# Gathering the first two expert blocks' rows inside the output stage of a hybrid decoder step

**Trace summary.** One profiled execution on the slowest core, in us unless ns is written; L12 is line 12 of the kernel. 1 busy time (PEld: TensorE's weight loads), 2 busy tenths in 40 slices (PEclk: granted clock), 3 DMA queues, 4 the chain that ended last, 5 costly groups with the idle time before them and its releaser, 6 DMA issues. The chain is left out here.

```text
span 2937.5 us, 47854 instructions
## 1 busy us (share of the span) xinstructions
PE 2730.8 (93%) x17669; PEld 1458.6 (50%) x17669; DVE 1979.8 (67%) x4072; ACT 835.8 (28%) x1765; POOL 377.5 (13%) x532
## 2 busy tenths in 40 slices
PE   8999999999999899997899869999999999999950
PEld 4555555555555488884454424444444444444420
DVE  5777667776677666665987666666665666566649
ACT  2222222222222265563443302122222222222222
POOL 1112111121111103341000000000000000000023
PEclk9999999999999999998999979999999999999975
DMA  8322232223332175647564559999999999999968
GB/s 310 134 83 82 100 124 104 82 82 100 117 111 82 49 214 166 198 145 242 190 220 159 205 203 403 411 415 410 415 409 413 409 412 414 410 409 413 406 233 347
DMA packets 192263, 722.00 MB, mean 246 GB/s; under 512 B 63008, under 2 KB 99888, under 8 KB 166576
## 3 DMA queue, kind: packets, MB, share of 16 engines
q1 hardware_dynamic: 161152, 610.19, 54.1%
q0 software_dynamic: 23568, 85.34, 8.5%
q10 hardware_dynamic: 7456, 25.37, 2.4%
HBM read 616.48 MB, written 171.47 MB: 268 GB/s over the span
## 5 line engine op out<-in xcount | busy, mean ns | idle before, releaser
L386 PE MATMUL z_ps<-w_in,xT 128*128 128x512 f32 x1792 | 790.4, 594 | 2.4 <-DMA w_in<-in_w_in_dram 2.4
L386 PEld LDWEIGHTS z_ps<-w_in,xT 128*128 128x128 f32 x1792 | 333.0, 191 | 380.0 <-issue 380.0
L2081 PE MATMUL a_ps<-w_gate,xT 128*64 128x512 f32 x1024 | 456.7, 599 | 3.4 <-DVE hidden L2181 2.8
L2081 PE MATMUL a_ps<-w_up,xT 128*64 128x512 f32 x1024 | 456.7, 599 | 0.0
L2165 DVE COPY hiddenT<-h_ps 128x384 f32<-128x384 f32 x64 | 35.7, 557 | 377.3 <-PE h_ps L2099 377.3
L2081 PEld LDWEIGHTS a_ps<-w_gate,xT 128*64 128x64 f32 x1024 | 135.8, 138 | 287.3 <-issue 286.3
L1413 PE MATMUL o_ps<-w_out,catT 128*128 128x512 f32 x512 | 232.1, 607 | 12.7 <-DMA catT<-scratch_catT 11.8
L2109 PE MATMUL ya_ps<-w_down,hiddenT 128*64 128x512 f32 x1024 | 235.5, 602 | 1.3 <-ACT y L2038 1.3
L2090 PE MATMUL b_ps<-w_gate,xT 128*32 128x256 f32 x2048 | 233.4, 380 | 0.0
L2090 PE MATMUL b_ps<-w_up,xT 128*32 128x256 f32 x2048 | 233.4, 380 | 0.0
L2177 DVE RECIPROCAL sig_a<-sig_a 64x512 f32<-64x512 f32 x64 | 214.1, 3345 | 2.2
(11 more groups left out here) (376 smaller groups left out, 4104.6 us busy)
## 6 DMA issues: line engine op xcount, KB each, us to landing
w_gate<-in_w_expert_gate_dram SPq DMA_DIRECT2D x64, 2048.0 KB, 9.1
w_up<-in_w_expert_up_dram SPq DMA_DIRECT2D x64, 2048.0 KB, 15.2
w_down<-in_w_expert_down_dram SPq DMA_DIRECT2D x64, 2048.0 KB, 16.0
scratch_y_slots<-y ACTq DMA_DIRECT2D x64, 384.0 KB, 10.4
scratch_y_slots<-blank POOLq DMA_DIRECT2D x6, 2688.0 KB, 15.2
w_in<-in_w_in_dram SPq DMA_DIRECT2D x7, 2048.0 KB, 18.0
scratch_att<-att_rows SPq DMA_DIRECT2D x48, 264.0 KB, 2.3
parts<-scratch_att SPq DMA_DIRECT2D x16, 792.0 KB, 5.8
```

The source lines that it names most:

```text
L386: last = nc.tensor.matmul(z_ps[(u + g) % 2][:], xT[:, u, t, :], w_in[:, t, Z_COLUMN[g]:Z_COLUMN[g] + 512], start=(t == 0), stop=(t == KT - 1))
L2081: last = nc.tensor.matmul(a_ps[k * WIDE:(k + 1) * WIDE, :], xT[:, u, c, 0:WIDE], w[:, u, c, :], start=(c == 0), stop=(c == KT - 1))
```

**Old kernel.**

| what | value |
|---|---|
| median of 3 runs | 2938.78 us (2938.59 to 2940.5) |
| the profiled execution's own time | 2939.26 us |
| its span | 2937.5 us |
| TensorE matmul busy | 2730.8 us, 93% |
| VectorE busy | 1979.8 us, 67% |
| ScalarE, GpSimd busy | 28%, 13% |
| DMA moved | 722.00 MB, 246 GB/s on average |
| `w_gate`, `w_up`, `w_down` loads, issue to landing | 64 each of 2 MB; median 9.1, 15.2, 16.0 us |
| last store to `hrows` issued | 1685.51 us |
| down weights of blocks 0 and 1 issued together | 1706.13 us |
| third gather (block 2) issued | 1727.95 us |
| gate weights of block 2 issued | 1733.15 us |

**Computes.**

```python
xp = xp + mixer_output(hg_o, zg, att_o, hg_norm_g[l], w_out[l], xp.dtype)
xp = xp + channel_mixer(rmsnorm(xp, norm_ffn_g[l]), w_route_group[l], w_route_expert[l],
                        w_expert_gate[l], w_expert_up[l], w_expert_down[l])
...
def hier_route(h, w_rg, w_re):        # top-1 group of 8, then top-2 of its 8 experts
    lg = hf @ w_rg.astype(jnp.float32)
    _, gi = lax.top_k(lg, 1)
    ...
    tv, ti = lax.top_k(jax.nn.softmax(le, axis=-1), TOP_K_INNER)
    return gi * EXPERTS_PER_GROUP + ti, gates
...
    xb = h[slot_tok].reshape(nblk, blk, D)
    def run(args):
        xs, e = args
        return (jax.nn.silu(xs @ w_g[e]) * (xs @ w_u[e])) @ w_d[e]
    # results scattered back, weighted by the gates; one final rmsnorm
```

**Modification.** The tiles `index` and `rows`, and the gathers' semaphores `rows_in`, are now made outside both stages, so that the output stage can use them. On VectorE, the drain of the turned table moves from behind the counting of the blocks to ahead of most of it, and a copy of the first two columns of `token_of` into `index` follows. GpSimd, at the end of its program of the output stage, waits for the stored rows and for that copy, and issues the gathers of blocks 0 and 1. In the expert stage the two gathers and the two index copies are gone; what counted them is counted by stand-ins.

```diff
@@ project_out_and_route
+        still, pool_carrier = sb("still4", [1, 1]), sb("pool_carrier4", [1, 1])
+        still_ready, first_indexed = sem("still_ready4"), sem("first_indexed4")
...
             pool.wait_ge(stored, 32)
+            nc.gpsimd.memset(still[:], 0.0).then_inc(still_ready, 1)
+            for u in range(2):
+                pool.wait_ge(h_stored[u], 16 * (TILES // 2 + 1 - u))
+            pool.wait_ge(first_indexed, 1)
+            for u in range(2):
+                pool.wait_ge(still_ready, u + 1)
+                nc.gpsimd.tensor_tensor(pool_carrier[:], still[:], still[:], ALU.add).then_inc(still_ready, 1)
+                pool.indirect_dma_start(out=E["rows"][u][:], out_offset=None, in_=S["hrows"],
+                                        in_offset=bass.IndirectOffsetOnAxis(ap=E["index"][:, u:u + 1], axis=0))\
+                    .then_inc(E["rows_in"][u], 16)
...
             dve.wait_ge(counted, 1)
             chain(nc.vector.tensor_scalar(count[:], count_ps, -1.0, 0.0, ALU.add, ALU.max))
+            dve.wait_ge(table_turned, 1)
+            chain(nc.vector.tensor_copy(own_rank[0:CAP, 0, :], a_ps[0:CAP, 0, 0:EXPERTS]))
+            chain(nc.vector.scalar_tensor_tensor(R["token_of"][:, 0:EXPERTS], a_ps[0:CAP, 0, EXPERTS:P], float(P),
+                                                 own_rank[0:CAP, 0, :], ALU.mult, ALU.add))
+            nc.vector.tensor_copy(E["index"][:], R["token_of"][:, 0:2]).then_inc(first_indexed, 1)
             chain(nc.vector.tensor_copy(count_i[:], count[:]))
...
             chain(nc.vector.tensor_tensor(R["first"][:], through[:], blocks[:], ALU.subtract))
-            dve.wait_ge(table_turned, 1)
-            chain(nc.vector.tensor_copy(own_rank[0:CAP, 0, :], a_ps[0:CAP, 0, 0:EXPERTS]))
-            chain(nc.vector.scalar_tensor_tensor(R["token_of"][:, 0:EXPERTS], a_ps[0:CAP, 0, EXPERTS:P], float(P),
-                                                 own_rank[0:CAP, 0, :], ALU.mult, ALU.add))
             dve.wait_ge(experts_done, 1)
             chain(nc.vector.tensor_copy(R["block_expert"][:, 0:P], expert_ps))
@@ experts
-        index = sb("index", [CAP, 2], I32)
-        rows = [sb(f"rows{u}", [CAP, D]) for u in range(2)]
+        index, rows, rows_in = E["index"], E["rows"], E["rows_in"]
...
             n = pairs(pool)
-            gather(0, 0, 0)
-            gather(1, 1, 0)
+            for b in range(2):
+                if b:
+                    pool.wait_ge(carried, b)
+                nc.gpsimd.tensor_tensor(carrier[:], still[:], still[:], ALU.add).then_inc(carried, 1)
...
-            take_index(0, 0, 0)
-            take_index(1, 1, 0)
+            nc.vector.memset(loaded_before[:, 4:5], 0.0).then_inc(index_ready, 2)
             drain_rows(0, 0, 0)
@@ build
+            early = semaphores(nc, of_experts)
+            E = {"index": of_experts.enter_context(nc.sbuf_tensor("index", [CAP, 2], I32)),
+                 "rows": [of_experts.enter_context(nc.sbuf_tensor(f"rows{u}", [CAP, D], F32)) for u in range(2)],
+                 "rows_in": [early(f"rows_in6{u}") for u in range(2)]}
```

More of the change, by code:

```diff
@@ L1191, in load_expert, with project_out_and_route @@
     eng.dma_start(dst, A[name][0, bass.ds(expert, 1), :, :].rearrange("o (p t) n -> p (o t) n", p=P)).then_inc(arrived, 16)
-def project_out_and_route(nc, A, S, O, R, W):
+def project_out_and_route(nc, A, S, O, R, W, E):
     with ExitStack() as ctx:
@@ L1897, in _, with experts @@
             chain(nc.vector.tensor_tensor(R["first"][:], through[:], blocks[:], ALU.subtract))
-            dve.wait_ge(table_turned, 1)
-            chain(nc.vector.tensor_copy(own_rank[0:CAP, 0, :], a_ps[0:CAP, 0, 0:EXPERTS]))
-            chain(nc.vector.scalar_tensor_tensor(R["token_of"][:, 0:EXPERTS], a_ps[0:CAP, 0, EXPERTS:P], float(P),
-                                                 own_rank[0:CAP, 0, :], ALU.mult, ALU.add))
             dve.wait_ge(experts_done, 1)
             chain(nc.vector.tensor_copy(R["block_expert"][:, 0:P], expert_ps))
-def experts(nc, A, S, R, W):
+def experts(nc, A, S, R, W, E):
     with ExitStack() as ctx:
@@ L1943, in experts @@
         late_ps = ps("late_ps", [P, 512])
-        gate_in, up_in, down_in, rows_in, y_stored = ([sem(f"{n}6{u}") for u in range(2)] for n in
-                                                      ("gate_in", "up_in", "down_in", "rows_in", "y_stored"))
+        gate_in, up_in, down_in, y_stored = ([sem(f"{n}6{u}") for u in range(2)] for n in
+                                             ("gate_in", "up_in", "down_in", "y_stored"))
         a_done, b_done, down_done = sem("a_done6"), sem("b_done6"), sem("down_done6")
@@ L2424, in build @@
                 prompt_attention(nc, A, S, O, R, W)
-                project_out_and_route(nc, A, S, O, R, W)
+                project_out_and_route(nc, A, S, O, R, W, E)
             W["down"] = of_experts.enter_context(nc.sbuf_tensor("w_down", [P, 2, FF // P, D], F32))
-            experts(nc, A, S, R, W)
+            experts(nc, A, S, R, W, E)
         combine(nc, A, S, R)
```

**Effect.** The edit hardly moved the run time (-0.26%).

| | kernel before | changed kernel |
|---|---|---|
| median | 2940.6 us (20 runs, 2935.47 to 2945.79) | 2932.44 us (20 runs, 2929.28 to 2942.47) |
| ratio, 95% interval | | 0.9974, 0.9966 to 0.9983 |
| profiled span | 2937.5 us | 2933.1 us |

The change makes the kernel faster by 0.26%, which is 7.6 us of 2940.6 (5.0 to 10.0 by the interval). The forecast was 12. Of the miss against the predicted 2927 us, 1.8 us are the base, which was 2938.78 us in the first three runs and 2940.6 in twenty; the size of the gain is the part to explain. The profiled executions took 2939.26 us (before) and 2934.91 us (changed), so the difference of their spans, 4.4 us, is not the gain.

A forecast was written before the change was run, and what follows sets the result against it. The prediction took TensorE at the seam to be bound by block 0's gather: transposes at 1705.4 instead of 1717.43 us, 12.0 us earlier. 2938.8 - 12.0 = 2926.8 us, stated as 2927.0 for a slower first start, range 2924.5 to 2931.0.

The forecast's parts named there:

- What bounds the seam: At the output-to-expert seam, block 0's gather, slowed by 4 MB of down weights beside it, delays TensorE's transposes to 1717.43 us.
- When the rows are in: End of output stage: gathers issued at about 1701.0 and 1702.3 us, 3.9 us each, rows in at about 1705 and 1706.5.
- The price of the longer chain on VectorE: End of output stage: three operations (1.16 us) ahead of the counting; closing cast at about 1703.5 us, where it was 1702.70.
- The begin of the expert stage: After the output stage: expert stage begins 0.8 us later, at 1705.4 us, and TensorE transposes at once, 12.0 us earlier.
- The way to the other side: Expert stage: if transfers set its pace, the 12 us return as weight waits, giving 2939.6 us; no separate chance given.

**Why the prediction was wrong in its size.**

The main cause of the gain is that the gather of the first expert block's rows no longer shares the DMA engines with 4 MB of down weights: with those loads alone held back, the first transposes of the rows started 6.74 us earlier, against 8.00 us in the changed kernel, which is 7.6 us faster. The main cause of its falling short of the forecast 12 us is that GpSimd's drain at the end of the output stage waits for the gathers to land: it lasted 6.68 us and ended at 1712.3, when every other engine had been at the closing barrier since 1708.2. Starts at the seam between the two stages are counted from VectorE's first step of counting the blocks, because the part ahead of it took up to 4.2 us more or less in single executions; the transposes started 10.69 us behind that step, and 18.69 before.

- What bounds the seam: right. The prediction said that the first gather is slow only because of the down weights beside it. With the gathers left in the expert stage and the down loads alone held back until they had landed, the first rows were used 4.34 us after the gather's issue in place of 11.08, the transposes started 6.74 us earlier, and the kernel took 0.9979 of the time before (6.2 us less). The Trainium skill says in "DMA: Bandwidth & Descriptors", section "Queues, rings and completion order", that a DMA engine takes turns between the queues that have work for it, packet by packet. The trace of the kernel before agrees for part of the time: from 1712 to 1715 us the profile counts 58 packets of the loads' queue and 63 of GpSimd's. But it counts none of GpSimd's until 1710.8 us, 4.4 us after the first gather's issue, against 80 of the loads; without the loads beside them, packets moved within 2 us of the issue. Why the first one comes so late was not tried.
- When the rows are in: nearly right. The gathers were forecast to be issued at 1701.0 and 1702.3 us, which is 2.3 and 3.6 us behind the first step of the counting; they were, at 2.39 and 3.74. They landed 4.4 and 4.9 us after issue and not 3.9, the time of a gather that had the queues to itself; that two in a row slow each other is likely but was not tried.
- The price of the longer chain on VectorE: right. 0.8 us were forecast, and VectorE's last operation of the stage, the closing cast, ended 0.75 us later.
- The begin of the expert stage: this step failed. The prediction put it at 1705.4 us, as close behind VectorE's last operation as before, and let TensorE transpose at once; the barrier's wait for the new transfers was put at nothing. That price came from a stage end at which GpSimd had nothing in flight. The stage began 5.71 us behind the cast, 4.1 us more than the 1.62 of before, and that is all that is missing: 12.0 forecast less 4.1 is 7.9, against 8.00 in the trace.
- What holds the barrier: the landing, not GpSimd's own work. With 4 MB of other loads put beside the gathers, and the gathers themselves unchanged, the drain grew from 6.7 to 16.0 us and every engine began the stage 9.3 us later. With the drain taken away GpSimd was at work again 2.6 us after it had issued the second gather, with no rows in yet, the stage began 1.39 us behind the cast, and the transposes came 11.89 us earlier than in the kernel before: the forecast 12.0, at the seam. The timed gain of that kernel was 9.4 us (ratio 0.9968, interval 0.9952 to 0.9983, or 5.0 to 14.1 us), which neither confirms nor excludes 12 for the whole. The Trainium skill says in "Perfetto Trace Analysis", section "DMA Instruction — SWDGE (GPSIMD)", that the end shown for such an instruction is the end of descriptor writing and not of the data's movement; this trace agrees, with rows of 0.92 and 1.00 us for transfers that landed after 4.4 to 4.9 us. By those rows alone GpSimd is done at 1707.6 us, before VectorE.
- The evidence was in the trace of before: GpSimd's drain of the same stage lasted 11.16 us there, until 0.6 us after the landing of the 2 MB load issued just ahead of it. It ended 119 us ahead of the stage end, so it cost nothing and no wait showed it.
- The way to the other side, that transfers and not TensorE set the expert stage's pace, didn't happen: TensorE is busy 240.00 of 240 us there (1760 to 2000 us), as before, and the first result is stored 8.2 us earlier behind the counting's first step (50.7 against 58.9 us).

**What to carry to other kernels.**

In a stage that ends in an all-engine barrier with a drain, a GpSimd transfer started for the next stage has a price: its landing becomes part of the stage end for every engine (4.1 us here), and any other load that slows it there makes it worse (9.3 us more with 4 MB beside it). Either the barrier must be one that leaves it in flight, which brought the transposes another 3.89 us forward here, or the transfer stays behind the barrier and the large loads are held until it has landed, which gave 6.7 of the 8.0 us with one pair of waits. Before a transfer is moved across a barrier, look at the drains of the engine that issues it, also where nobody waited for them.

**What the runs showed of the hardware that had not been expected.**

GpSimd's drain ended 0.6 to 0.7 us after its last outstanding transfer had landed, whatever that was: a 2 MB load in the kernel before (drain 11.16 us), two gathers in the changed kernel (6.68 us, of which 2.0 were spent on issuing them), the same two beside 4 MB (15.98 us). SyncE's drain took 0.12 us with 4 MB outstanding.

In the kernel without the drain the gain at the first transposes is not all kept through the first product, the multiplication by the gate and up weights of block 0. TensorE had been nearly idle, and started at the lower of its two clock levels (1.2 GHz, a granted clock of 0.50). In that kernel the stretch from 1710 to 1715 us is at 0.50 throughout, and its pairs of matmuls took 1.06 to 1.12 us until one that starts at 1714.78 took 0.72, 7.4 us after the start at 1707.41; in the changed kernel the first short pair (0.62 us) starts at 1719.24, 5.6 us after the start at 1713.61. The end of that product, seen by ScalarE's first operation on it, came 2.9 us earlier than in the changed kernel and not 3.89. It was made good later, where that kernel had the full clock (2.4 GHz) from 1730 to 1740 us and the changed one 0.83: its first result is stored 4.6 us earlier (46.1 against 50.7 us behind the counting's first step). Here are these stretches of the kernel without the drain, and the last one of the changed kernel:

```profile
1710.00:1715.00 5.00, 5.00 (x14) 1.40 (x12) 4.86 (x5) 0.00 (x0) 0.00 (x0) 0.50 0.89 370
...
1730.00:1740.00 10.00, 10.00 (x102) 4.84 (x100) 9.66 (x14) 0.97 (x2) 1.23 (x2) 1.00 0.78 289
```

```profile
1730.00:1740.00 10.00, 8.25 (x32) 3.14 (x32) 9.54 (x14) 0.00 (x0) 0.00 (x0) 0.83 1.00 396
```

The kernel before has such a slower stretch as well (0.85), and the kernel before with the down loads held has none (1.00):

```profile
1730.00:1740.00 10.00, 7.23 (x70) 3.30 (x64) 9.63 (x13) 0.38 (x1) 0.00 (x0) 0.85 0.69 261
```

```profile
1730.00:1740.00 10.00, 7.23 (x40) 2.63 (x32) 9.60 (x13) 0.38 (x1) 0.00 (x0) 1.00 0.86 338
```

By estimate from the 0.83, this is 3.4 us at half clock, worth 1.7 us. These are single executions. Why the clock rises at a different distance from the start, and whether the slower stretch belongs to a kernel or to an execution, was not tried.
